# Eight operand forms per layer move from VectorE to GpSimd, the gating unit's normalisation from VectorE to ScalarE, and low parts of the forms come later

### What does this kernel compute?

```python
h = rms_norm(x, norm_g)
proj = h @ w_in
(q, k, v, z_a, p_in, z_b, u, v_sgu, z_c, glu_a, glu_b, z_d, merge) = jnp.split(proj, SPLIT_POINTS, axis=-1)
q = apply_rope(rms_norm(q.reshape(B, S, N_Q_HEADS, HEAD_DIM), q_norm_g), cos, sin)
k = apply_rope(rms_norm(k.reshape(B, S, N_KV_HEADS, HEAD_DIM), k_norm_g), cos, sin)
o_a = window_attention(q, k, v, attn_sinks)
o_b = multiscale_pool(p_in, pool_mix, pool_scale)
o_c = spatial_gating(u, v_sgu, sgu_ln_g, sgu_ln_b, sgu_w, sgu_b)
o_d = conformer_conv(glu_a, glu_b, conv_w, conv_b, conv_ln_g, conv_ln_b)
branches = jnp.stack([o_a * silu(z_a), o_b * silu(z_b), o_c * silu(z_c), o_d * silu(z_d)], axis=2)
branch_out = jnp.einsum('bsnw,nwd->bsnd', branches, w_branch)
mixed = jnp.sum(sigmoid(merge) * branch_out, axis=2)
return x + mixed @ w_out
```

### What was edited?

GpSimd makes the eight forms of a layer, each behind the low part of one unit: VS1-4 to VS1-7 and Q1-0 to Q1-3. The third form is now x22 plus x11's form and not its negative; `sum_x` subtracts the product p6 instead of adding it, and the fourth form keeps its value. ScalarE normalises `vs` with eight activations (Identity with a scale and a shift per partition), four behind each of the high parts that `next_high` makes at KV1-1 and KV1-2; VectorE computes the shifts, one small instruction. The root of the variance moves from k == 4 of Q1 to k == 6. VectorE's form_rests 0 to 5 no longer stand between forms: 2 and 3 come behind bn_aggr, 0 and 1 behind the shifts, 4 and 5 behind Q's two normalises. `square_q` waits for the form_rests whose operands it overwrites.

```diff
+        FORM_AT = [("VS1", 4), ("VS1", 5), ("VS1", 6), ("VS1", 7), ("Q1", 0), ("Q1", 1), ("Q1", 2), ("Q1", 3)]
...
+            def form(L, n):
+                at = slice(n % 2 * 2, n % 2 * 2 + 2)
+                b11, b12, b22, b21 = (q[:, at, :] for q in (x11, x12, x22, x21))
+                if n == 0:
+                    pool.wait_ge(h_ready, (L + 1) * 2 * KT)
+                if n >= 4:
+                    pool.wait_ge(form_made, 8 * L + n - 1)
+                if n < 2:
+                    op = nc.gpsimd.tensor_tensor(b11, b11, b12, ALU.subtract)
+                elif n < 4:
+                    op = nc.gpsimd.tensor_tensor(b12, b22, b12, ALU.subtract)
+                elif n < 6:
+                    op = nc.gpsimd.tensor_tensor(b22, b22, b11, ALU.add)
+                else:
+                    op = nc.gpsimd.tensor_tensor(b21, b22, b21, ALU.subtract)
+                op.then_inc(form_made, 1)
...
                         low(L, loaded(L, name, k), name, k)
+                        if (name, k) in FORM_AT:
+                            form(L, FORM_AT.index((name, k)))
...
-                        pe.wait_ge(form_ready, L * 8 + {"p5": 2, "p7": 4, "p6": 6, "p4": 8}[q])
+                        pe.wait_ge(form_ready, L * 8 + {"p7": 2, "p5": 4, "p6": 6, "p4": 8}[q])
...
-                pe.wait_ge(vs_ready, L + 1)
+                pe.wait_ge(vs_ready, TT * (L + 1))
...
+            def normal_vs(L, tiles):
+                act.wait_ge(vs_scales, L + 1)
+                for t in tiles:
+                    nc.scalar.activation(vs[:, t, :], vs[:, t, :], ACT.Identity, bias=shift[:, t:t + 1],
+                                         scale=rstd[:, 1, t:t + 1]).then_inc(vs_ready, 1)
...
             def square_q(L, n):
                 tile = (4, 6, 0, 2)[n]
+                act.wait_ge(form_ready, 8 * L + (2 if n < 2 else 4))
...
-                    if k == 4:
+                    if k == 6:
                         act.wait_ge(sgu_var, L + 1)
...
                 for k in range(1, 4):
                     next_high(L, "KV1", k)
+                    if k < 3:
+                        normal_vs(L, range(4 * k - 4, 4 * k))
...
-                add(x_, x_, BANK_AP["b"]).then_inc(taken["b"], 1)
+                sub(x_, x_, BANK_AP["b"]).then_inc(taken["b"], 1)
...
-                for n in range(8):
-                    dve.drain()
-                    form(L, n)
-                    if n >= 2:
-                        form_rest(L, n - 2)
...
                 op.then_inc(sgu_var, 1)
+                form_rest(L, 2)
+                form_rest(L, 3)
                 dve.wait_ge(sgu_root, L + 1)
                 nc.vector.reciprocal(rstd[:, 1, :], rstd[:, 0, :])
                 dve.drain()
-                for t in range(TT):
-                    op = nc.vector.tensor_scalar(vs[:, t, :], vs[:, t, :], mv[:, t, 0:1], rstd[:, 1, t:t + 1],
-                                                 ALU.subtract, ALU.mult)
-                op.then_inc(vs_ready, 1)
+                scaled(shift[:], mv[:, :, 0], -1.0, rstd[:, 1, :], ALU.mult).then_inc(vs_scales, 1)
+                form_rest(L, 0)
+                form_rest(L, 1)
                 mean_squares(L, 0)
                 mean_squares(L, 1)
                 normalise(L, 0)
                 normalise(L, 1)
+                form_rest(L, 4)
+                form_rest(L, 5)
                 rotate(L, 0)
```

More of the change, by code:

```diff
@@ L239, in hybrid_block @@
         mv = place("mv", [P, TT, 2], F32)
+        shift = place("shift", [P, TT], F32)
         rstd = place("rstd", [P, 2, TT], F32)
@@ L298, in hybrid_block @@
         sgu_root = sem("sgu_root")
+        vs_scales = sem("vs_scales")
         vs_ready = sem("vs_ready")
@@ L1318, in h_all @@
                         h_rest(stage, k - 2)
[L1320 to L1333, removed]
             def form_rest(L, n):
```

### What did one profiled run look like?

The page is one execution under the profiler, slowest core; times in us unless marked ns, Lnnn a source line. Parts: engine busy times, 40 slices in busy tenths (PEclk is TensorE's granted clock), DMA queues, the critical chain, the costliest instruction groups (busy, mean ns, idle before and its releaser), DMA issues.

```text
span 2110.3 us, 27107 instructions
## 1 busy us (share of the span) xinstructions
PE 2081.9 (99%) x9676; PEld 1711.9 (81%) x9676; DVE 1292.5 (61%) x1510; ACT 823.1 (39%) x1571; POOL 1286.9 (61%) x987
## 2 busy tenths in 40 slices
PE   6999999999999999999999999999999999999999
PEld 5888877788887888888888888778888878888887
DVE  7875544688988635335378845447888875452331
ACT  5434555233223335324344245443332243343331
POOL 5557544677678667654455664447766866675543
PEclk9999999999999999999999999999999999999999
DMA  5322232313341344314543132323134313434163
GB/s 190 87 64 96 66 120 81 120 51 76 81 96 44 71 84 81 135 55 155 156 129 97 55 100 86 100 95 99 51 80 91 76 41 80 90 70 140 50 199 100
DMA packets 114277, 197.24 MB, mean 93 GB/s; under 512 B 12256, under 2 KB 21216, under 8 KB 114144
## 3 DMA queue, kind: packets, MB, share of 16 engines
q1 hardware_dynamic: 96864, 164.70, 25.4%
q0 software_dynamic: 9216, 16.78, 6.0%
q10 hardware_dynamic: 8064, 14.03, 1.8%
HBM read 153.52 MB, written 41.94 MB: 93 GB/s over the span
## 4 chain that ended last, share of the span: by engine, by line
PE 95%; DVE 3%; ACT 1%; issue 0%; DVEq 0%; DMA 0%; SPq 0%; ACTq 0%
PE acc L616 79%; PE acc L664 6%; PE aux L664 4%; PE aux L736 1%; PE aux L755 1%; PE aux L746 1%; DVE pt L1280 1%; PE aux L699 1%; DVE pool L1273 0%; PE aux L766 0%; PE aux L712 0%; PE aux L773 0%; DVE blo L1276 0%; PE acc L805 0%; ACT prob L1065 0%
## 5 line engine op out<-in xcount | busy, mean ns | idle before, releaser
L541 POOL TENSOR_TENSOR wlo<-raw,whi 128x512 fp32r<-128x512 f32 x464 | 633.3, 1366 | 560.3 <-ACT whi L870 559.4
L616 PE MATMUL acc<-fhi,whi 128*128 128x512 f32 x2048 | 804.7, 393 | 0.0
L616 PE MATMUL acc<-fhi,wlo 128*128 128x512 f32 x2048 | 797.2, 389 | 0.0
L616 PE MATMUL acc<-flo,whi 128*128 128x512 f32 x2048 | 797.0, 389 | 0.0
L870 ACT ACTIVATE whi<-raw 128x512 fp32r<-128x512 f32 x464 | 290.8, 627 | 525.7 <-PE acc L616 398.1
L616 PEld LDWEIGHTS acc<-fhi,whi 128*128 128x128 f32 x2048 | 384.7, 188 | 83.3 <-issue 2.7
L616 PEld LDWEIGHTS acc<-flo,whi 128*128 128x128 f32 x2048 | 384.6, 188 | 80.9 <-issue 2.3
L616 PEld LDWEIGHTS acc<-fhi,wlo 128*128 128x128 f32 x2048 | 384.5, 188 | 80.4
L541 POOL TENSOR_TENSOR wlo<-wsum,whi 128x512 fp32r<-128x512 f32 x192 | 269.2, 1402 | 180.6 <-ACT whi L870 180.5
L1280 DVE SCALAR_TENSOR_TENSOR aux<-conv,allp,aux 128x1024 f32<-128x1024 f32 x232 | 299.0, 1289 | 20.4 <-issue 0.9
L616 PE MATMUL acc<-bhi,whi 128*128 128x512 f32 x512 | 201.7, 394 | 0.0
(11 more groups left out here) (182 smaller groups left out, 2349.7 us busy)
## 6 DMA issues: line engine op xcount, KB each, us to landing
raw<-wstream SPq DMA_DIRECT2D x464, 256.0 KB, 2.7
md<-prev POOLq DMA_DIRECT2D x64, 256.0 KB, 4.3
x<-x SPq DMA_DIRECT2D x32, 256.0 KB, 4.9
md<-prev SPq DMA_DIRECT2D x32, 256.0 KB, 3.6
out<-x ACTq DMA_DIRECT2D x32, 256.0 KB, 2.2
mx<-md SPq DMA_DIRECT2D x24, 256.0 KB, 4.8
qd<-qst ACTq DMA_DIRECT2D x16, 256.0 KB, 2.2
qs<-qd SPq DMA_DIRECT2D x16, 256.0 KB, 2.8
```

Of the source, the lines that this page charges most:

```text
L541: nc.gpsimd.tensor_tensor(wlo[:, f % SLOTS, :], src, whi[:, f % SLOTS, :].bitcast(F32), ALU.subtract).then_inc(lo_made, 1)
L616: mm = nc.tensor.matmul(dst, w, m[:, kt0 + k, cols], start=first and k == 0 and n == 0, stop=last and k == UK - 1 and n == 2, skip_group_c ...
```

### What were the times without the change?

| | us |
|---|---|
| median of 3 runs | 2114.64 (2114.01 to 2114.9) |
| the profiled execution's own time | 2112.07 |
| its span, first to last instruction | 2110.3 |
| TensorE busy | 2081.9 (99%) |
| VectorE busy | 1292.5 (61%) |
| GpSimd busy | 1286.9 (61%) |
| ScalarE busy | 823.1 (39%) |

### What did the forecast say?

TensorE, busy 99%, was taken to bound the kernel. Stalls at Q1-4 of 2.47 + 2.62 = 5.1 us on the profiled 2112.07 gave 2117.2; as that execution lay 2.57 under the median, 2119.7 us, range 2114.4 to 2124.2.

### Faster or slower?

Run time stayed within half a per cent, up by 0.19%.

The changed kernel takes 2118.53 us, the median of 12 runs (2116.56 to 2120.53), beside 2114.69 us (12 runs, 2113.23 to 2115.89) for the kernel before: a ratio of 1.0019, 95% interval 1.0011 to 1.0027, so 3.8 us slower with 2.3 to 5.7 us in the interval. Forecast were 5.1 us. Measured once more in a later batch it stood at 1.0015, 1.0006 to 1.0023. The median's 3.8 us lie just under the 0.2% (4.2 us) that the forecast drew as a line.

The account below looks back on a forecast made before the run.

Parts of the forecast that it names:

- The bound: Whole kernel: TensorE is busy 99%; work taken off VectorE is worth only what TensorE waits for it, here nothing.
- GpSimd's cycle: GpSimd, VS1-4 to Q1-3: low part 1.25 us plus form 2.40 us to the next start, against TensorE's 2.72 per unit.
- c: Time of one GpSimd cycle of low part and form, forecast as 3.65 us.
- The stall from the cycle: At Q1-4, layer 0: lead spent at 0.93 us per unit over eight units, low part 1.38 us late for TensorE.
- The lock term: Before Q1-4: form_rest(2) takes SBUF ahead of GpSimd's low part, adding 1.09 us; 2.47 us in all in layer 0.
- The sum of 5.1 us: Both layers' stalls at Q1-4, locks included: 2.47 + 2.62 us.
- Not given back: After Q1: the stall stays in the total, since VectorE and ScalarE follow TensorE through every later stage.
- 1 (the lead suffices): At Q1-4: with a form under 2.27 us and form_rest missing the gap, TensorE never waits; 2114.6 us, chance 0.19.
- 2: Lower clock after the stalls, or a wait at the first sgu mix: 3.4 us more, about 2123; chance 0.06.
- its argument against the clock: At the pooling mixes: the equal wait of 3.6 us before 685 left the clock at 1.00.
- 3: At the mixes: VectorE's backlog reaches a TensorE wait, at most 7.2 us faster, 2107 at best; chance 0.03.

Follow-up runs that it names:

- e4: The kernel before with only the gating unit's normalisation moved to ScalarE, VectorE making the shifts, forms on VectorE: ratio 1.0003, 2115.01 us.
- e2: The changed kernel with form_rest 2 and 3 moved behind the shifts, after the root of the variance: ratio 1.0014, 2117.5 us.
- e1: The changed kernel with the last form of a layer behind the low part of Q1-5 instead of Q1-3: ratio 1.0012, 2117.47 us.
- e8: The changed kernel with its forms spread behind VS1-4, 5, 7, Q1-0, 2, 3, 5, 6 and ScalarE's roundings moved to match: ratio 1.0009, 2116.61 us.
- e5: The changed kernel with forms 0 and 1 behind VS1-3 and forms 2 to 7 behind VS1-4 to Q1-1: ratio 1.0031, 2121.12 us.
- e3: The changed kernel with seven more unread 128x256 adds on GpSimd per layer, ahead of low parts VS1-5 to Q1-3: ratio 1.0052, 2126.95 us.

### Why was the prediction right, and where it was not?

- **The bound.** Right: work off VectorE and onto ScalarE was worth nothing, since TensorE waited for neither. e4 shows the ScalarE part at 1.0003, and the waits on VectorE at the mixes and before VS1 kept their lengths.
- **GpSimd's cycle.** Forecast 2.44 us for a form and c = 3.65; measured 2.40 and 3.61. The value read off GpSimd's own rows, 1.15 us of data per 512 elements, was the good one. The Trainium skill (GPSIMD Engine Reference, section 3.1) led by estimate to 2.36 us, as near from the other side; its rule that elementwise work belongs on VectorE held for the forms, as no run with forms on GpSimd was faster than the kernel before.
- **The stall from the cycle.** Forecast 1.38 us in layer 0; Q1 grew by 1.36. That it fits so well has an element of chance: 8 x 0.04 us less cycle, and 0.05 us (87.00 + 1.27 to 88.32) instead of 0.15 from low part to TensorE, came against 0.16 us by which Q1 really began before the piece of the chain, 0.11 less lead to VS1-4, and the two restarts of TensorE (0.34 instead of 0.23 us to the next matmul).
- **The lock term: wrong.** The step "it goes ahead of the low part of Q1-4. Its 1.09 us of data are added" failed. It asked 5.66 us after form 5 (79.79 to 85.45), as forecast, though four bn_stats (2.47 us) and not two lay in between. But form_rest waited and GpSimd's row went on; e2 takes form_rest away and Q1 stays. The sum of 5.1 us is 2.2 too high by this term; without it, it would have been 2.9, and the traces show 2.75. That 5.1 came so near the first batch's 3.8 us has luck in it: about 1.1 us of the 3.8 lie outside Q1, in places that the forecast did not have.
- **Not given back.** Right: behind Q1 the stages have their old lengths.
- **Left open.** The first batch's 3.8 us is 1.1 over what Q1 explains, e1's 2.4 is 1.4 over and e8's 1.8 is 1.5 over, the repetition's 2.5 nothing. Each excess lies inside its interval. The mean granted clock of the runs goes with it: 0.994 in 10 of 12 runs of the first batch and in 10 of 11 of both e1 and e8, but in only 2 of 11 of the repetition. The 82 runs of the kernel before beside the experiments all lie at 0.995 to 0.997, and beside the repetition they took 2115.8, 2115.1 and 2112.5 us in the mean at 0.995, 0.996 and 0.997. In the traces the lower clock stands at the start, in VS1 of layer 0 and behind the pooling mixes, never in Q1. Of all runs with forms on GpSimd 45 of 78 are at 0.994, of all others 4 of 126, so it does seem to come with the forms; how they would bring it about no run shows. The wait on `prob` in layer 1 comes with the change as well, 1.15 us, and can be part of the excess. In the traces with forms on GpSimd VS1 begins at 51.62 to 53.77, in those without at 50.64 to 52.10, but nothing in the program ahead of VS1 differs, and eight traces against five don't settle whether that is chance.
- **Rivals.** 1 (the lead suffices) is what e8 makes true by placing. 2 did not come where it was placed: the clock behind the stalls was 1.00, and the first mix had 4.4 us of room. But its argument against the clock used only the wait before 685 us in the kernel before; the equal wait in layer 1 of the same trace was followed by a mean of 0.76, and lower clock at these waits is part of what the changed kernel's runs took. 3 did not come: the changed kernel was not faster, and the waits at the mixes stayed at 7.2 us.

### What carries over to other kernels?

Between two engines that pass work through a few slots, compare the cycle of the filling engine, all its new work included, with that of the draining one, and multiply the difference by the length of the row: a lead is a stock, and work spread at a rate that the drain allows (e8) cost 0.25 us in the stage where the same work in one block (the change) cost 2.75. A pause must be looked up in every pass of a loop before work is put into it: e5's was there only in the first layer. And where a kernel's runs scatter by more than the effect, the length of one stage between two of TensorE's starts decides what the medians can't. It says nothing of the other stages, though: those must be compared one by one as well, with the granted clock and the waits in each.

### What did the runs show of the hardware?

- GpSimd's two-input fp32 operation took 0.64 us for 256, 1.29 for 512 and 2.40 for 1024 elements per partition, where VectorE did not hold it up.
- Which engine gets SBUF next is not settled by who has waited longer. In the changed kernel a form_rest of VectorE stood for 6.5 us behind GpSimd instructions that followed each other; it had asked 0.8 us into one of them, in e1 0.85 us into one (8.85 us) and in e3 1.0 us into one (8.71 us). In e8 the same form_rest asked 0.07 us into form 5 and was let in before the next low part:

```profile
81.02 3.41 DVE L1314 TENSOR_TENSOR flo<-x,fhi 128x1024 fp32r<-128x1024 f32 x1
```

  Form 5 ended at 83.34, and 81.02 + 3.41 = 84.43 is 1.09 us later. The moment of asking may be what differs; that was not tested. The Trainium skill (SBUF — State Buffer, section "Who interferes with whom") calls the pair of ports a lock held for the whole instruction, with the loser fully blocked. The traces agree as far as it goes for one instruction: each waiter ran its full 1.08 to 1.15 us only after the other's end.
- The wait before VS1 in layer 0 was followed by a stretch at the lower clock in all ten traces where it lasted 4.0 us (VS1 23.5 to 24.2 us), and by none in the three where it lasted 3.4 to 3.6 us (VS1 21.8 to 21.9 us). But the length of a wait did not settle it: of the 26 waits at the pooling mixes, 25 of 3.6 to 3.9 us and one of 2.9, 21 were followed by a mean granted clock of 0.55 to 0.80 over 7 us and 5 by 1.00, and both came in one trace of the kernel before.
